# Combining expert rows in four 64-wide tiles, TensorE's other products in bunches behind every fourth set, and a rearranged first stage

**Profile.** How to read it: one execution, slowest core, us unless ns; L and a number is a source line. 1 busy time by engine, 2 the same in 40 slices (tenths; PEclk the granted TensorE clock), 3 DMA queues, 4 the chain that set the end, 5 groups by cost and what they waited for, 6 DMA issues and landing times.

```text
span 1923.2 us, 14587 instructions
## 1 busy us (share of the span) xinstructions
PE 1516.0 (79%) x4112; PEld 697.7 (36%) x4112; DVE 1143.4 (59%) x2799; ACT 428.6 (22%) x1089; POOL 1001.0 (52%) x1057
## 2 busy tenths in 40 slices
PE   5899998758889888876788788876788667767665
PEld 5444456543443343322333334322233222222222
DVE  6442056855666666666666656766565666666743
ACT  1111144422222122122221212222112112112111
POOL 3000000046666656666666666666666666666663
PEclk9899989879999999999999999999999999999998
DMA  9757301178999999999999999999999999999995
GB/s 301 267 216 199 122 32 23 39 268 307 356 360 338 395 346 362 368 358 371 373 371 367 361 358 359 367 364 371 347 363 366 368 363 366 368 373 365 369 371 224
DMA packets 190150, 603.92 MB, mean 314 GB/s; under 512 B 31199, under 2 KB 31607, under 8 KB 189911
## 3 DMA queue, kind: packets, MB, share of 16 engines
q0 software_dynamic: 147456, 536.94, 74.4%
q1 hardware_dynamic: 42263, 64.82, 10.3%
q10 hardware_dynamic: 352, 1.25, 0.2%
HBM read 599.58 MB, written 3.34 MB: 313 GB/s over the span
## 4 chain that ended last, share of the span: by engine, by line
PE 29%; POOL 22%; DMA 20%; issue 14%; DVE 9%; another core or an unknown queue 3%; ACT 1%; SPq 1%; DVEq 0%; POOLq 0%
PE pair L802 12%; POOL big L587 11%; PE pair L597 11%; POOL region_v L587 10%; DMA big<-in_expert_up,expert_idx 7%; DMA big<-in_expert_down,expert_idx 5%; DMA region_v<-in_expert_up,expert_idx 4%; DMA region_v<-in_expert_down,expert_idx 3%; PE pair L660 2%; DVE big L1338 2%; DVE region_v L1338 2%; PE pair L634 2%; DMA big<-in_w_ada 1%; PE pair L751 1%
## 5 line engine op out<-in xcount | busy, mean ns | idle before, releaser
L802 PE MATMUL pair<-big 128*128 128x512 f32 x1024 | 516.4, 629 | 176.8 <-DMA big<-in_expert_up,expert_idx 130.8
L802 PE MATMUL pair<-region_v,big 128*128 128x512 f32 x1024 | 503.8, 616 | 148.3 <-DMA region_v<-in_expert_up,expert_idx 111.8
L1338 DVE CUSTOM_DVE_ANT_0 big<-big,pair 128x1024 f32<-128x1024 f32 x256 | 312.2, 1220 | 255.0 <-DMA big<-in_expert_down,expert_idx 222.2
L1338 DVE CUSTOM_DVE_ANT_0 region_v<-region_v,pair 128x1024 f32<-128x1024 f32 x256 | 312.0, 1219 | 185.7 <-DMA region_v<-in_expert_down,expert_idx 156.7
L802 PEld LDWEIGHTS pair<-big 128*128 128x128 f32 x1024 | 181.0, 195 | 450.8 <-issue 421.4
L587 POOL DMA_INDIRECT big<-in_expert_up,expert_idx x256 | 245.3, 958 | 184.0 <-issue 65.3
L802 PEld LDWEIGHTS pair<-region_v,big 128*128 128x128 f32 x1024 | 180.1, 193 | 418.3 <-issue 395.4
L587 POOL DMA_INDIRECT region_v<-in_expert_up,expert_idx x256 | 241.5, 943 | 169.3 <-issue 68.6
L587 POOL DMA_INDIRECT region_v<-in_expert_down,expert_idx x256 | 243.7, 952 | 93.5 <-issue 69.0
L587 POOL DMA_INDIRECT big<-in_expert_down,expert_idx x256 | 245.3, 958 | 87.5 <-issue 70.0
L977 ACT ACTIVATE big<-ident,big 128x128 f32<-128x128 f32 x512 | 168.1, 391 | 316.6 <-DVE big L1295 152.4
(11 more groups left out here) (142 smaller groups left out, 1048.6 us busy)
## 6 DMA issues: line engine op xcount, KB each, us to landing
big<-in_w_ada SPq DMA_DIRECT2D x12, 2048.0 KB, 15.7
big<-in_w_in SPq DMA_DIRECT2D x6, 2048.0 KB, 13.3
big<-in_w_query SPq DMA_DIRECT2D x4, 2048.0 KB, 10.6
big<-in_w_out SPq DMA_DIRECT2D x2, 2048.0 KB, 13.0
region_v<-in_expert_down,expert_idx POOLq DMA_INDIRECT x256
big<-in_expert_down,expert_idx POOLq DMA_INDIRECT x256
big<-in_expert_up,expert_idx POOLq DMA_INDIRECT x256
region_v<-in_expert_up,expert_idx POOLq DMA_INDIRECT x256
```

Source lines behind the costliest of these rows:

```text
L802: last = nc.tensor.matmul(pair[t % 2][:, s * HALF:(s + 1) * HALF], diag[:, j, :], places[place][:, s * HALF:(s + 1) * HALF], start=(h == 0 ...
L1338: v.tensor_tensor_reduce(out=places[place], in0=places[place], in1=u_cur[:, :], scale=1.0, scalar=0.0, op0=ALU.mult, op1=ALU.add, accum_ou ...
```

**Old kernel.**

| | before |
|---|---|
| median of 3 runs | 1921.78 us (1917.76 to 1924.56) |
| profiled execution: its time, its span | 1925.05 us, 1923.2 us |
| TensorE (PE) busy | 1516.0 us, 79% |
| VectorE (DVE) busy | 1143.4 us, 59% |
| ScalarE (ACT) busy | 428.6 us, 22% |
| GpSimd (POOL) busy | 1001.0 us, 52% |
| gathers (software DMA queue) | 536.94 MB, 74.4% of 16 engines' span |
| HBM traffic over the span | 313 GB/s |
| combining matmuls, L802 | 516.4 + 503.8 us busy, 2,048 instructions |

**Computes.**

```python
mod = silu(c) @ w_ada + b_ada                      # six rows of 1024: shift, scale, gate, twice
h = layer_norm(x) * (1 + sc_a) + sh_a
proj = h @ w_in                                    # then neighbourhood and differential attention
x = layer_norm(alpha * x + (1 + g_a) * (attention @ w_out), ln1_g, ln1_b)
h = layer_norm(x) * (1 + sc_f) + sh_f
qc = h @ w_query                                   # 8 heads, two half keys of 128 each
expert, g = top16(scores of sub_keys)              # per token and head, of 16384 experts
act = gelu(sum(expert_down[expert] * h, axis=-1))  # 16 rows of 1024 per token and head
f = sum((g * act) * expert_up[expert])             # over 8 heads and 16 experts
out = layer_norm(alpha * x + (1 + g_f) * f, ln2_g, ln2_b)
```

**Patch.** The combining of a set, two products 128 deep and 128 wide over 512 columns each, becomes four products 64 deep and 64 wide over 512 columns. Each pair of row half and column half of the array is used once; the halves of the sums of a tile lie in two banks, crosswise in the partitions. The diagonal is built from two 64-wide identities one above the other, so ScalarE writes 64 columns rather than 128, and the sums are read by four half-size operations. Every step of SCHEDULE moves to the last set of its group of four (`| 3`). In the first stage x and four smaller inputs are loaded by ScalarE's queue rather than the SyncE queue ahead of the weights, VectorE sums whole chunks, and the mean and variance of x come from ScalarE's accumulations and GpSimd rather than VectorE's statistics.

```diff
+BLOCK = P // 2
...
-        STEPS.setdefault(_first + _n // _rate, []).append(_step)
+        STEPS.setdefault((_first + _n // _rate) | 3, []).append(_step)
...
+        def sum_block(t, r, s):
+
+            lo = ((r + s) % 2) * BLOCK
+            return bank[2 * (t % 2) + r][lo:lo + BLOCK, :]
...
-            for r in range(GRID_H):
-                sp.dma_start(x_sb[r::GRID_H, :, :], x[0, r * GRID_W:(r + 1) * GRID_W, :]
-                             .rearrange("(t p) d -> p t d", p=COLS)).then_inc(x_in, 16)
-            sp.dma_start(na_place_sb, na_place).then_inc(place_in, 16)
-            sp.dma_start(t5_place_sb, t5_place).then_inc(t5_in, 16)
-            sp.dma_start(t5_lhs, t5_bias).then_inc(t5_in, 16)
-            sp.dma_start(keys_nat, sub_keys[0].rearrange("a n k -> n a k")).then_inc(keys_in, 16)
...
+            nc.gpsimd.tensor_tensor(block_ident[:, :], ident[:, 0:BLOCK], ident[:, BLOCK:P], ALU.add)\
+              .then_inc(blocks_set, 1)
...
-            def sum_blocks(n):
-
-                pool.wait_ge(w_in_slot[n], 16)
-                acc, w, k0 = pool_sum[:, n % 2, :], w_slot[n], ADA_ON_DVE[n]
-                link(nc.gpsimd.tensor_scalar(acc, w[:, k0, :], c_exp[:, k0:k0 + 1], None, ALU.mult))
-                for k in range(k0 + 1, KB):
-                    link(nc.gpsimd.tensor_scalar(pool_tmp, w[:, k, :], c_exp[:, k:k + 1], None, ALU.mult))
-                    last = nc.gpsimd.tensor_tensor(acc, acc, pool_tmp, ALU.add)
-                    if k < KB - 1:
-                        link(last)
-                last.then_inc(pool_summed, 1)
...
+            pool.wait_ge(row_summed, TILES)
+            nc.gpsimd.tensor_scalar(mean4[:, :], x_sums[:, 0, :], -1.0 / D, None, ALU.mult).then_inc(mean_ready, 1)
+            pool.wait_ge(sq_summed, TILES)
+            link(nc.gpsimd.tensor_scalar(var4, x_sums[:, 1, :], 1.0 / D, LN_EPS, ALU.mult, ALU.add))
+            link(nc.gpsimd.tensor_tensor(rstd4, var4, neg_half, ALU.pow))
+            nc.gpsimd.tensor_tensor(shift4[:, :], mean4[:, :], rstd4, ALU.mult).then_inc(shift_ready, 1)
...
-                if n == 1:
-                    pool.wait_ge(c_ready, 1)
-                    for i in range(ADA_FIRST):
-                        if ADA_ON_DVE[i] < KB:
-                            sum_blocks(i)
...
-                if ADA_ON_DVE[n] < KB:
-                    pe.wait_ge(pool_summed, sum(k < KB for k in ADA_ON_DVE[:n + 1]))
                 for b in range(4):
                     last = nc.tensor.matmul(mod_ps[:, 4 * n + b:4 * n + b + 1], first_sum[:, n, b * P:(b + 1) * P],
-                                            ones[:, 0:1], start=True, stop=(ADA_ON_DVE[n] == KB))
-                    if ADA_ON_DVE[n] < KB:
-                        last = nc.tensor.matmul(mod_ps[:, 4 * n + b:4 * n + b + 1], pool_sum[:, n % 2, b * P:(b + 1) * P],
-                                                ones[:, 0:1], start=False, stop=True)
+                                            ones[:, 0:1], start=True, stop=True)
...
-                    pe.wait_ge(sums_read, 2 * (t - 1))
+                    pe.wait_ge(sums_read, 4 * (t - 1))
                 place = PLACE_OF["up", at]
                 pe.wait_ge(diag_done, at + 1)
                 pe.wait_ge(place_in_use[place], 16 * USES["up", at])
                 for s in range(2):
-                    last = nc.tensor.matmul(pair[t % 2][:, s * HALF:(s + 1) * HALF], diag[:, j, :],
-                                            places[place][:, s * HALF:(s + 1) * HALF],
-                                            start=(h == 0 and j == 0), stop=(h == PEER_HEADS - 1 and j == TOPK - 1))
+                    for r in range(2):
+                        rows = slice(r * BLOCK, (r + 1) * BLOCK)
+                        last = nc.tensor.matmul(sum_block(t, r, s), diag[rows, j, :],
+                                                places[place][rows, s * HALF:(s + 1) * HALF],
+                                                start=(h == 0 and j == 0), stop=(h == PEER_HEADS - 1 and j == TOPK - 1))
...
+            nc.scalar.dma_start(na_place_sb, na_place).then_inc(place_in, 16)
+            for r in range(GRID_H):
+                nc.scalar.dma_start(x_sb[r::GRID_H, :, :], x[0, r * GRID_W:(r + 1) * GRID_W, :]
+                                    .rearrange("(t p) d -> p t d", p=COLS)).then_inc(x_in, 16)
+            nc.scalar.dma_start(t5_place_sb, t5_place).then_inc(t5_in, 16)
+            nc.scalar.dma_start(t5_lhs, t5_bias).then_inc(t5_in, 16)
+            nc.scalar.dma_start(keys_nat, sub_keys[0].rearrange("a n k -> n a k")).then_inc(keys_in, 16)
...
+                    act.wait_ge(x_in, 16 * GRID_H)
+                    for t in range(TILES):
+                        nc.scalar.activation(x_norm[:, t, :], x_sb[:, t, :], ACT.Copy,
+                                             accum_out=x_sums[:, 0, t:t + 1]).then_inc(row_summed, 1)
+                    act.wait_ge(mean_ready, 1)
+                    for t in range(TILES):
+                        nc.scalar.activation(x_norm[:, t, :], x_sb[:, t, :], ACT.Square, bias=mean4[:, t:t + 1],
+                                             accum_out=x_sums[:, 1, t:t + 1]).then_inc(sq_summed, 1)
...
-                    nc.scalar.activation(diag[:, j, :], ident[:, :], ACT.Copy,
+                    nc.scalar.activation(diag[:, j, :], block_ident[:, :], ACT.Copy,
...
-            dve.wait_ge(x_in, 16 * GRID_H)
-            for t in range(TILES):
-                for s in range(2):
-                    last = v.bn_stats(stats[:, s, :], x_sb[:, t, s * HALF:(s + 1) * HALF])
-                link(last)
-                link(v.bn_aggr(mean_var4[:, t, :], stats[:, :, :]))
-            v.tensor_copy(var4, mean_var4[:, :, 1]).then_inc(var_ready, 1)
             dve.wait_ge(c_exp_done, 1)
             link(v.tensor_scalar_add(c_exp, c_exp, 1.0))
             link(v.reciprocal(c_exp, c_exp))
-            v.tensor_tensor(c_exp, c_exp, c_col, ALU.mult).then_inc(c_ready, 1)
-            dve.wait_ge(c_ready, 1)
-            rsqrt_var(TILES)
-            v.scalar_tensor_tensor(out=shift4[:, :], in0=mean_var4[:, :, 0], scalar=-1.0, in1=rstd4,
-                                   op0=ALU.mult, op1=ALU.mult).then_inc(shift_ready, 1)
+            link(v.tensor_tensor(c_exp, c_exp, c_col, ALU.mult))
...
-                ks = ADA_ON_DVE[n] if n < ADA_FIRST else KB
                 link(v.tensor_scalar(acc, w[:, 0, :], c_exp[:, 0:1], None, ALU.mult))
-                for k in range(1, ks):
+                for k in range(1, KB):
...
             for n in range(ADA_FIRST):
                 sum_chunk(n)
+                if n == 1:
+                    dve.wait_ge(t5_in, 32)
+                    v.tensor_copy(t5_rep[:, :].rearrange("p (h r) -> p h r", h=DIFF_HEADS),
+                                  t5_lhs.unsqueeze(2).to_broadcast([T5_BUCKETS, DIFF_HEADS, T5_COPIES])).then_inc(t5_ready, 1)
...
-                    v.tensor_tensor(sums[:, half], pair[t % 2][:, half], mods[:, 3, half], ALU.mult)\
-                     .then_inc(sums_read, 1)
-                dve.wait_ge(sums_read, 2 * (t + 1))
+                    for r in range(2):
+                        rows = slice(r * BLOCK, (r + 1) * BLOCK)
+                        lo = ((r + s) % 2) * BLOCK
+                        v.tensor_tensor(sums[rows, half], sum_block(t, r, s), mods[lo:lo + BLOCK, 3, half], ALU.mult)\
+                         .then_inc(sums_read, 1)
+                dve.wait_ge(sums_read, 4 * (t + 1))
```

More of the change, by code:

```diff
@@ L58 @@
 IN_ORDER = [2, 5, 3, 4, 0, 1]
-ADA_ON_DVE = [KB, KB, 5, 5]
 STREAM = [("ada", i) for i in range(ADA_FIRST)]
@@ L260, in build @@
         ident = sb("ident", [P, P])
+        block_ident = sb("block_ident", [P, BLOCK])
         keys_t = sb("keys_t", [P, 2, NKEYS])
@@ L267, in build @@
         mod_cols = sb("mod_cols", [P, 2 * KB])
-        mean_var4 = sb("mean_var4", [P, TILES, 2])
+        x_sums = sb("x_sums", [P, 2, TILES])
+        mean4 = sb("mean4", [P, TILES])
         shift4 = sb("shift4", [P, TILES])
@@ L274, in build @@
         first_sum = region_h[:, 0:ADA_FIRST * HALF].rearrange("p (i n) -> p i n", i=ADA_FIRST)
-        pool_sum = region_h[:, ADA_FIRST * HALF:(ADA_FIRST + 2) * HALF].rearrange("p (i n) -> p i n", i=2)
-        pool_tmp = region_h[:, (ADA_FIRST + 2) * HALF:(ADA_FIRST + 3) * HALF]
         ln2_rows = mods[:, 1:3, :]
@@ L284, in build @@
         mix_t = region_qw[:, 7168:8192].rearrange("p (k s) -> p k s", k=KB)
-        diag = region_qw[:, 0:2048].rearrange("p (r m) -> p r m", r=TOPK)
+        diag = region_qw[:, 0:TOPK * BLOCK].rearrange("p (r m) -> p r m", r=TOPK)
         ln1_rows = region_qw[:, 2048:4096].rearrange("p (a d) -> p a d", a=2)
@@ L365, in build @@
         mod_ready = sem("mod_ready")
-        pool_summed = sem("pool_summed")
+        row_summed = sem("row_summed")
+        mean_ready = sem("mean_ready")
+        sq_summed = sem("sq_summed")
         t5_ready = sem("t5_ready")
@@ L376, in build @@
```

(23 more changed lines are left out.)

**Predicted.** The DMA engines were taken as the bound of the gathering stage, 96% busy in ordinary stretches. Sum: 1,921.8 - 36 (gathers) - 3 (end) - 8 (first stage) = about 1,875 us, range 1,840 to 1,908.

**Effect.** New time over old: 1.0058, so slower.

The changed kernel took 1935.41 us (median of 16 runs, 1927.16 to 1939.13) where the kernel before took 1924.35 us (median of 16 runs on the same chip, 1914.37 to 1933.07): ratio 1.0058, 95% interval 1.004 to 1.0075. It is slower by about 11 us. The profiled execution of it has a span of 1937.6 us, against 1923.2 us before.

What follows compares the result with a forecast made beforehand.

Steps and rivals of the forecast that it cites:

- The DMA engines would take 36 us from a shorter combining: Gathering stage: TensorE frees places sooner, DMA engines go from 96 or 97% to near full, about 2.5% of 1,430 us.
- The four tiles run side by side: Combining of a set: four 64-wide products in different array quarters take about 1 us instead of about 1.76 us.
- The bunches would be absorbed: Gathering stage: bunched query and output work delays four sets at a time; freed time and places behind absorb it.
- First stage 8 us: Before the gathers: last modulation column ready at about 46 us instead of 54.04 us, nearly all passed on.
- the estimate of 46 us for the last column: First stage: last modulation column ends there, with VectorE doing a whole chunk some 6 us behind its landing.
- End 3 us: Last four sets: halving their 7.03 us gains about 4 us, four half-size reads of the sums give one back.
- The strongest case against: Gathering stage: quarters run in turn, a set costs TensorE about 3.5 us, kernel near 2,280 us; slower at all: 0.08.

**Why the prediction was wrong.**

**The measured outcome.** Slower by 0.58%, because in the gathering stage two costs are larger than what the first stage gives. With the new first stage alone the kernel took 0.9941 of before (1901.88 against 1911.75 us, a gain of some 10 us). Adding the bunches alone to it gave 1912.59 us (+10.7 us), adding the four-tile combining alone 1909.73 us (+7.9 us). In ratios: 0.9941, plus 0.0077, plus 0.0048, makes 1.0066, and the whole change measured 1.0058 (1.004 to 1.0075). The medians make the bunches the larger cost, but the intervals of the two kernels overlap (0.9992 to 1.0043 with the bunches, 0.9972 to 1.0006 with the four tiles).

**The DMA engines would take 36 us from a shorter combining: wrong, the main miss.** The prediction read 99.7 us of GpSimd's waits as the time for which the length of TensorE's combining holds places, expected them mostly to go, and expected the DMA engines to go from 96 or 97% to nearly full once a set was shorter. Both halves fail. The waits rose to 132.0 us in the changed kernel, and with the combining cut to 16 of 512 columns they were still 101.3 us. GpSimd does wait for TensorE, but mostly for a signal that comes late: of its waits before, only 61.3 us ended when the products ended by the profile, 49.0 us of them in the first 200 of 1,024 gathers; the other 173.6 us ended, but for 3% of it, 1.8 us or more later, and 68 of the 98 such waits (151.7 of 168.4 us) right behind a recorded signal of TensorE. With sixteen columns 117 of 349 recorded signals were still over 1 us late, before 97 of 326; what delays them is not known. With 16 of 512 columns the kernel took 0.9899 of before, 0.4% less than with the full combining, with the DMA share still at 0.97. Of the 8 us that are 0.4%, 4 us lie behind the last gather (22.0 instead of 26.1 us), so the term put at 36 us was worth about 4 us even with nearly no combining. The kernels with the full and with the cut combining ran on two chips, each measured against the kernel before on its own.

**The four tiles run side by side: right, and it brought nothing.** A set took 1.09 us at the full clock (1.76 us before, 7.03 us for four sets), near the 1 us estimated. The Trainium skill, "TensorE: Matmul & The Clock Gate", Part 3 on packing small matmuls, says that products at different tile positions run at once, the pack costing little more than one of them. By that, the trace agrees: the whole set of four took 1.09 us, one 128-wide product 0.88 us (half of 1.76). But TensorE's granted clock fell to 0.55 between 1600 and 1800 us (0.98 before), near its lower level of 1.2 GHz of 2.4, and a set took 1.98 us there. The prediction had not reckoned with this. It cost no time by itself: with the old form cut to half of the columns the clock over the whole execution was 0.795, as low as with four tiles (0.807), and the kernel took 0.9902 of before; and with zero products added to the changed kernel the clock was back at 0.963 and it was 2.1% slower still.

**What the four tiles cost: not in the prediction.** The form has twice the combining instructions of TensorE (4,096 products with as many weight loads in place of 2,048). The full 128-wide combining with as many instructions, small products of zeros done in idle time, took 1.0064 of before instead of 0.9941; and four tiles with next to nothing to read took 0.9975 where the 128-wide form cut the same way took 0.9899. So the cost is not the reading by four tiles at once, and the number of TensorE instructions is what both pairs have in common; part of the first difference is TensorE being overfull where other products stand between the sets (waits for places 61.5 instead of 52.4 us). In the second pair the four-tile form differs in more than the number of its products, so their number as the whole cost is not shown. The instruction queue q8 carried 34 packets of 16 KB before and 50 after, of about 1.0 us each, on DMA engines that are at 97% already; with the zero products it carried 82, which is about 245 instructions of TensorE to a packet in all three. The Trainium skill, "Trainium Kernel Development and Optimization", Key Constraints, says that DMAs issued from the queues of SyncE, ScalarE and GpSimd all run on the same 16 DMA engines and interleave. No trace here shows whether q8's packets do so too; it would fit that the time in which one of sixteen gather packets was missing rose from 11.4 to 16.4%, and to 20.0% with 82 instruction packets. That these packets are the path from instructions to time is argued, not shown: the trace does not tell which DMA engine carries them, and sixteen of them do not by themselves make 131,072 packets of the gathers 1% longer.

**The bunches would be absorbed: wrong.** The prediction counted their work as a delay of four sets and left out who waits for their results. With the bunches added to the new first stage the kernel took 10.7 us more, GpSimd's waits for places sum to 66.0 instead of 52.4 us, and of its waits of over 5 us in the gathering, the first left out, there are four (5.48 to 7.61 us) instead of one (5.02 us). The traces show two ways. Only two banks take the other products, and four of the 71 bunches start a group whose bank still holds a result of the same bunch: TensorE stood still for 5.56 us inside one until ScalarE had copied that bank out (ScalarE itself had stood idle for 11.57 us until TensorE's late signal came), and GpSimd then waited 7.44 us for a place. And ScalarE works in order and stands at the copy of a bunch until TensorE has done it: for 10.42 us in one case, with VectorE behind it waiting 8.63 us for a square root and GpSimd 7.61 us for VectorE. No run gave the bunches more banks or other copies, so how the 10.7 us divide is not shown.

**First stage 8 us: right in size.** The new first stage alone made the kernel about 10 us faster. The first gather was issued 8.1 us earlier (380.5 against 388.6 us), but this is one execution: in the profiled executions of all kernels with this first stage it was issued at 377.9 to 385.6 us, so the agreement to a tenth is luck. The columns were ready 6.4 us earlier; the estimate of 46 us for the last column was 47.7 us. **End 3 us: right.** 22.4 instead of 25.8 us from the last gather to the end, although the four half-size reads cost 1.56 us more and not about 1 us.

**The strongest case against** (quarters one after another, near 2,280 us) did not happen. The real one was cheaper and came from elsewhere: the bunches, and the added instructions or whatever else the four-tile form brings.

**What to carry to other kernels.**

A wait that names an engine does not say that less work on that engine will end it. Here 99.7 us stood in TensorE's name, and cutting its combining from 512 to 16 columns left 101.3 us of them and returned 0.4%. Run that cut before building the faster form. Set the end of an instruction that the profile models beside the recorded signal of that engine before dating a release by it. Work that is gathered into bunches is waited for in bunches: a group that needs the bank of a result of its own bunch stops the bunch in its middle, and an engine that works in order and stands at a bunch's result holds up everything behind it. Splitting products into tiles doubles their instructions, and beside DMA engines at 97% the split form took half a per cent more although TensorE was idle a third of the time.

**What the runs showed of the hardware that was not expected.**

- TensorE's signals that a set was done came more than 1 us behind the end that the profile gives in 97 of 326 recorded cases before, 175 of 450 with the change and 117 of 349 with sixteen columns, and in 3 of 510 where TensorE was the bound (sixteen-column products issued four times, TensorE busy 100% between 1600 and 1700 us); VectorE's signals in 1 of 251 before. What delays them is open.
- Between 1600 and 1800 us TensorE's granted clock was 0.98 with the full 128-wide combining, 0.55 with the whole change and 0.50 with sixteen columns.
- Small products are not small at the half clock: sixteen instructions of 16 columns, 128 wide, took 3.43 us, 0.21 us each.
- Two small products more per set, ended before the rows were there, went with 1.2% more time (1.0064 instead of 0.9941 of the kernel before); part of it is TensorE being overfull where other products stand between the sets, and the way by which the rest slows the gathers stays open.
- Two reads of the sums on 128 partitions took 1.29 us and four on 64 partitions 2.85 us: half the partitions did not make an operation shorter.
